# A Hymba-style block on eight cores: the oldest half piece of the past moved into a piece that was half empty

## The chip, the cores and the metric

One Trainium2 chip, 8 cores, each on its own 256 tokens. The metric is the device time in microseconds (us) of the slowest core.

## What is computed

The reference is one layer on x (1 x 2048 x 1024) with a condition c. Cut to what matters here:

```python
mod = silu(c) @ w_ada + b_ada                      # 6 x 1024 modulation values
sh1, sc1, gt1, sh2, sc2, gt2 = split(mod)
h = rms_norm(x, g_pre_mix) * (1 + sc1) + sh1
hq, hf, hi, hgate, pv, aq, ak, av = split(h @ w_in)
mix = concat([hgrn2(hq, hf, hi, hgate), pool(pv), window_attention(aq, ak, av)]) @ w_out
x = x + gt1 * rms_norm(mix, g_post_mix)
h = rms_norm(x, g_pre_ffn) * (1 + sc2) + sh2
x = x + gt2 * rms_norm(conv_ffn(h), g_post_ffn)
```

The recurrence (hgrn2) needs its state from every earlier token: S_t = diag(f_t) S_(t-1) + (1 - f_t) i_t. The attention sees 128 tokens back, the pools 16.

## The kernel before, in words

Every core computes alone. It has a main part of 320 tokens (`MAIN`: its own 256 and the 64 ahead of them) and, for the recurrence's state alone, all 1728 tokens before these, as if all of them existed (masked by a bias where they don't). Matrix products are done in three passes over halves: each float32 operand is split into a high half (ScalarE copies it, `high...`) and a low half (VectorE or GpSimd subtracts, `low...`).

Tokens go in pieces of 128: three for the main part, of which the third, piece 2, holds only 64 tokens (its other 64 columns are set to zero at the start, L408), and `PAST` = 14 for the past, of which the oldest holds 64 that can be real. That is 17 pieces. Four are loaded at the start and kept (`KEPT`: pieces 0 to 3, `high_kept`, `low_kept`); the 13 others pass through the stage buffers. A piece is 24 matmuls of 128x512 (`piece`, L482) that give the forget gates and inputs of its tokens. Its tokens' root mean square comes from sums on TensorE (L516) for the kept pieces and from a second load `xt`, squared on ScalarE (`token_scale`, L792), for the others.

Start (0 to about 60 us): loads in the order of `ORDER`, all on SyncE's queue (stage buffers: six of them, a load waits until the buffer's last content is used up). VectorE forms the modulation values (`modulation`, L1112: one multiply with sum per 128 of the 6144), and with them the scaled weights W (L1133) and H (L1178).

Middle loop (from about 111 us): `for i in range(SLOTS)`, 16 slots, written out for each engine. In slot i TensorE does piece 4 + i (i up to 12), the decay of past piece i - 1 (`past_decay`, L595 and L597), a level of the within-chunk recurrence (i < 6, L544), and one step each of the attention's ten parts: scores in slot x + `ATT`, transposed columns (L567 to L573) in x + `ATT` + 2, values (L588) in x + `ATT` + 3; also the state of past piece i - 2 (L603). VectorE evacuates the piece of the slot before (`past_take`, L1192), forms logs (L1202) and differences (`past_exponent`, L1308), masks and normalises scores (L1316, L1327), adds the attention's low half (L1333), splits the piece two slots ahead (L1141), and does the number of modulations in `ADA_SLOTS`; in slots 8 and 11 the pools' windows (L1380 to L1388). ScalarE does softplus (L873 to L875), keys (L982), the exponentials of the attention, copies of the columns (L970, L971), attention high halves (L977), piece high halves (L825). After the last piece, slots 13 to 15 finish the chain, and ScalarE copies the first weights of the output projection, two in each of slots 13 and 14 (L802).

Output projection: `unit(12)` to `unit(19)`. It first does 36 matmuls of the attention's part (L498), for which all ten attention parts must be there; then the recurrence's output (L714), once VectorE has the five chunk states (L1393, L1398); ScalarE's copies of the pools (L1009), VectorE's splits of them (L1402, L1403), gating (L1412), the root (L811, L812), L1418, and the rest of the units. The low half of unit u is formed on GpSimd where u is odd (L415), on VectorE where it is even (L1125).

## Time and profile before

| | us |
|---|---|
| median of 2 runs | 492.31 (492.18 to 492.45) |
| the profiled execution | 492.29 |
| its span, slowest core (core 7) | 490.5 |
| spans of the eight cores | 488.3 to 490.5 |
| TensorE, VectorE, ScalarE, GpSimd busy | 449.8, 365.6, 270.0, 130.6 |

The time of a run is that of the slowest core. The span is from the first instruction to the last; a run's time is a little longer. PE is TensorE, DVE VectorE, ACT ScalarE, POOL GpSimd, SP SyncE. A number after L is a line of the kernel before; in the changed kernel the same code stands 24 to 60 lines further down.

### The profile page before, as it was taken

The numbers are of one execution on the slowest core, as the hardware profiler recorded it, in microseconds if no ns is written. First come the engines' busy times: TensorE is split into PE (matmuls) and PEld (weight loads), VectorE is DVE, ScalarE is ACT, GpSimd is POOL, SyncE is SP. The second block draws the span as 40 slices with busy tenths as digits, with TensorE's granted clock in tenths as the row PEclk, the third lists the DMA queues.
The fourth block names the chain that finished last, engine by engine and source line by source line (L and its number), as shares of the span: only waits on it lengthen the run. The fifth ranks groups of instructions, "written<-read, shape, count | busy, mean of one in ns | idle before, by whom it ended". The sixth has DMA issues, their size and how long they took to land.

```text
span 490.5 us, 8384 instructions; the slowest of 8 cores (488.3 to 490.5 us)
## 1 busy us (share of the span) xinstructions
PE 449.8 (92%) x3168; PEld 402.8 (82%) x3168; DVE 365.6 (75%) x603; ACT 270.0 (55%) x520; POOL 130.6 (27%) x73
## 2 busy tenths in 40 slices
PE   5799598999999999997998999999999999999992
PEld 4467467998787777875788889999999999899991
DVE  2788747976889888888756875878888887797723
ACT  2625737862656675765527564566665656634421
POOL 2046021000000000000305503444455555444523
PEclk9799999899999999999899999999999999999997
DMA  7993972574756678663824414465555556579802
GB/s 206 338 337 123 279 268 86 154 229 134 256 172 189 176 216 251 175 221 120 286 89 136 165 45 146 130 195 177 176 197 186 171 177 201 169 236 308 286 1 86
DMA packets 26216, 91.88 MB, mean 187 GB/s; under 512 B 3136, under 2 KB 4416, under 8 KB 26048
## 3 DMA queue, kind: packets, MB, share of 16 engines
q1 hardware_dynamic: 26176, 91.35, 58.9%
q8 instruction: 25, 0.41, 0.4%
q14 instruction: 15, 0.12, 0.1%
HBM read 90.29 MB, written 1.05 MB: 186 GB/s over the span
## 4 chain that ended last, share of the span: by engine, by line
PE 54%; DVE 27%; ACT 8%; issue 4%; DMA 4%; SPq 1%; DVEq 1%; POOL 0%; ACTq 0%; POOLq 0%
PE ps L498 33%; PE ps L768 9%; DVE stage L1112 7%; PE ps L482 3%; DMA KEPT_X<-xc 3%; DVE ring L1141 2%; DVE ring L1125 2%; DMA stage<-wada 2%; DVE WP L1133 2%; PE ps L629 1%; DVE pFI L1192 1%; ACT ring L825 1%; ACT ring L802 1%; DVE SM L1327 1%; PE ps L747 1%
## 5 line engine op out<-in xcount | busy, mean ns | idle before, releaser
L415 POOL TENSOR_TENSOR ring<-stage,ring 128x1024 fp32r<-128x1024 f32 x35 | 99.6, 2846 | 273.6 <-ACT ring L802 273.3
L498 PE MATMUL ps<-H,ring 128*128 128x258 f32 (+2 forms) x1248 | 158.1, 289 | 1.9 <-DVE H L1462 1.2
L498 PEld LDWEIGHTS ps<-H,ring 128*128 128x128 f32 x1248 | 155.7, 191 | 3.5 <-issue 2.7
L482 PE MATMUL ps<-WP,ring 128*128 128x512 f32 x408 | 99.9, 402 | 3.3 <-DVE WP L1133 3.3
L802 ACT ACTIVATE ring<-stage 128x1024 fp32r<-128x1024 f32 x82 | 83.7, 1050 | 32.0 <-DMA stage<-wu 14.3
L482 PEld LDWEIGHTS ps<-WP,ring 128*128 128x128 f32 x408 | 77.1, 192 | 21.2 <-issue 5.2
L1125 DVE TENSOR_TENSOR ring<-stage,ring 128x1024 fp32r<-128x1024 f32 x47 | 63.0, 1341 | 16.0 <-ACT ring L802 11.9
L768 PE MATMUL ps<-HID,ring 128*128 128x256 f32 x528 | 64.2, 283 | 1.6 <-DVE HID L1491 1.2
L768 PEld LDWEIGHTS ps<-HID,ring 128*128 128x128 f32 x528 | 63.6, 192 | 2.2 <-DVE HID L1491 1.4
L1112 DVE SCALAR_TENSOR_TENSOR stage<-stage,CT 128x1024 f32<-128x1024 f32 x32 | 46.3, 1446 | 4.6 <-DMA stage<-wada 2.3
L1066 ACT ACTIVATE cv<-ps,PARS 128x256 f32<-128x256 f32 x44 | 24.0, 556 | 16.0 <-PE ps L498 15.4
L1499 DVE TENSOR_TENSOR cv<-cv 128x256 f32<-128x256 f32 x22 | 24.6, 1118 | 4.4 <-ACT cv L1079 3.9
L1484 DVE SCALAR_TENSOR_TENSOR cv<-ps,PARS,cv 128x256 f32<-128x256 f32 x44 | 21.2, 481 | 8.6 <-ACT cv L1066 5.4
L1081 ACT ACTIVATE HID<-cv 128x256 fp32r<-128x256 f32 x22 | 9.2, 418 | 32.2 <-DVE cv L1499 32.2
L1112 DVE SCALAR_TENSOR_TENSOR stage<-stage,ps 128x1024 f32<-128x1024 f32 x16 | 19.5, 1218 | 7.5 <-ACT CT L844 5.0
L1485 DVE SCALAR_TENSOR_TENSOR cv<-ps,PARS,cv 128x256 f32<-128x256 f32 x44 | 21.3, 484 | 1.6
L498 PE MATMUL ps<-H,early 128*128 128x258 f32 x96 | 14.5, 311 | 6.2 <-DVE H L1178 6.2
L498 PEld LDWEIGHTS ps<-H,early 128*128 128x128 f32 x96 | 13.4, 210 | 7.5 <-DVE H L1178 5.5
L1141 DVE TENSOR_TENSOR ring<-stage,ring 128x1024 fp32r<-128x1024 f32 x13 | 15.9, 1224 | 2.3 <-ACT ring L825 1.6
L1491 DVE TENSOR_TENSOR HID<-cv,HID 128x256 fp32r<-128x256 f32 x22 | 9.4, 426 | 10.6 <-ACT HID L1081 10.6
L1026 ACT ACTIVATE tmp<-ps 128x258 f32<-128x258 f32 (+1 forms) x16 | 6.1, 382 | 17.8 <-PEq L776 8.5
L423 POOL TENSOR_TENSOR XM<-KEPT_X,RB 128x1024 f32<-128x1024 f32 x3 | 7.2, 2397 | 27.9 <-ACT RB L812 27.9
(234 smaller groups left out, 584.1 us busy)
## 6 DMA issues: line engine op xcount, KB each, us to landing
stage<-wu SPq DMA_DIRECT2D x86, 512.0 KB, 4.4
stage<-wada SPq DMA_DIRECT2D x48, 512.0 KB, 5.9
stage<-xc SPq DMA_DIRECT2D x13, 512.0 KB, 5.5
stage<-xt SPq DMA_DIRECT2D x13, 512.0 KB, 5.9
W<-wfi SPq DMA_DIRECT2D x4, 512.0 KB, 16.0
KEPT_X<-xc SPq DMA_DIRECT2D x3, 512.0 KB, 9.8
XR<-xr SPq DMA_DIRECT2D x1, 1032.0 KB, 9.9
out<-M SPq DMA_DIRECT2D x4, 256.0 KB, 2.6
```

The lines of the kernel that those rows point to most:

```text
L415: pool.tensor_tensor(lo, raw(it), hi.bitcast(fp32), ALU.subtract).then_inc(s["lo_p"], 1)
L482: ins = mm(ps[:, bank(it), :], x[:, a, k, :], WP[:, z, k, :], start=(k == 0 and not a and not z), stop=(k == KD - 1 and z == 1))
L498: ins = mm(ps[:, bank(it), 0:n], w[:, a, k, :], rhs(z, k), start=(k == 0 and not a and not z), stop=(k == KD - 1 and z == 1))
L768: ins = mm(ps[:, to, 0:OWN], split_of(("w", u))[:, a, b % 8, :], HID[:, z, k, :], start=(k == 0 and not a and not z), stop=(k == NFF - 1 a ...
L802: act.activation(next(halves_of(it)), raw(it), ACT.Copy).then_inc(s["hi_w"], 1)
L1066: act.activation(cv[:, u % 4, :], ps[:, bank(it), 2:EXT], ACT.Identity, scale=pcol("conv_w")[:, 2 * 2 * NFF + blk:2 * 2 * NFF + blk + 1], ...
L1112: stt(raw(it), raw(it), 1.0, c_act, ALU.mult, ALU.mult, accum_out=MOD[:, i:i + 1]).then_inc(s["mod_done"], 1)
L1125: tt(lo, raw(it), hi.bitcast(fp32), ALU.subtract).then_inc(s["lo_v"], 1)
L1141: tt(lo, raw(it), hi.bitcast(fp32), ALU.subtract).then_inc(s["lo_y"], 1)
L1484: step(stt(y, ps[:, bank(it), 1:EXT - 1], tap(1), y, ALU.mult, ALU.add))
L1485: stt(y, ps[:, bank(it), 0:EXT - 2], tap(0), y, ALU.mult, ALU.add).then_inc(s["conv_done"], 1)
L1499: tt(cv[:, (2 * j) % 4, :], cv[:, (2 * j) % 4, :], cv[:, (2 * j + 1) % 4, :], ALU.mult).then_inc(s["prod"], 1)
```

## The change

- Piece 2 gets the 64 oldest tokens in its empty half: their x is loaded at the start, as `OLD_X` (512 KB, the whole oldest piece, of which 64 columns are used), after modulation block 10. ScalarE copies its high half and squares it, VectorE forms its low half; the memset of the empty half goes. The sum of squares covers 512 columns, not 448. The evacuation of piece 2 gets one more instruction, into `OZ`.
- The oldest piece is no longer one of the loop's: 12 pieces pass through it, not 13; with the piece go its two loads (x and xt), its split, its evacuation and its token scale. Its softplus, logs, decay, difference, keys and state remain, over 64 partitions, in slots 12 to 14.
- The loop has 15 slots, not 16. `ATT` is 1: each attention part is a slot earlier. The windows are in slots 7 and 10.
- The loop does 17 modulations, not 20. One of the other three stands after the gating in the output projection, two ahead of the low half of unit 16, with the sum of the modulation values (`other_modulations`) behind them. Their loads stand behind that of unit 15.
- The weight copies for the output projection stand in ScalarE's slots 12 and 13, VectorE's low halves in slots 13 and 14.

```diff
@@ constants and tables @@
+OWN_PIECES = PIECES - 1
+OLDEST = PAST - 1
+COLS = KWIN + CH
-ATT = 2
-SLOTS = max(PAST - 1, ATT + 2 * NC) + 3
+ATT = 1
+SLOTS = PAST + 1
-ADA_SLOTS = (1, 1, 1, 1, 1, 2, 2, 2, 1, 2, 2, 1, 2, 1)
+ADA_SLOTS = (1, 1, 1, 1, 1, 2, 2, 1, 2, 2, 1, 2)
+ADA_MIX = len(ADA_LATER) - ADA_EARLY - sum(ADA_SLOTS)
-WINDOW_SLOTS = (8, 11)
+WINDOW_SLOTS = (7, 10)
@@ start @@
-            step(pool.memset(ring[:, MAINP - 1, :, :, CH:].bitcast(fp32), 0.0))
+            act.wait_ge(s["old_loaded"], 16)
+            act.activation(split_of(("x", MAINP - 1))[:, 0, :, CH:P], old_x, ACT.Copy).then_inc(s["hi_old"], 1)
+            act.activation(SQ[:, :, KWIN:COLS], old_x, ACT.Square).then_inc(s["sq_x"], 1)
+                    dve.wait_ge(s["hi_old"], 1)
+                    tt(lo, old_x, hi.bitcast(fp32), ALU.subtract).then_inc(s["lo_old"], 1)
@@ evacuation of piece 2 (vector) @@
+                if p == MAINP - 1:
+                    old = past_rows(OLDEST)
+                    stt(OZ[old, :], ps[old, bank(it), 0:256], rsp[old, p:p + 1], bias_fi[old, 0:256], ALU.mult, ALU.add)\
+                        .then_inc(s["f_main"], 1)
@@ loop, tensor @@
-                if 0 <= i - 1 < PAST:
+                if 0 <= i - 1 < OLDEST - 1:
                     past_decay(i - 1)
-                if 0 <= i - 2 < PAST:
+                if 0 <= i - 2 < OLDEST - 1:
                     past_state(i - 2)
+                if i == OLDEST - 1:
+                    past_decay(i)
+                if i == OLDEST:
+                    past_decay(i)
+                    past_state(i - 1)
@@ loop, scalar @@
-                if 0 <= i - 2 < PAST:
+                if 0 <= i - 2 < OLDEST - 2:
                     past_keys(i - 2)
+                if i == OLDEST - 1:
+                    past_keys(i - 1)
+                    past_softplus(OLDEST)
+                if i == OLDEST:
+                    past_keys(i - 1)
...
+                if i == OLDEST:
+                    past_keys(i)
-                elif i < PAST + 1:
+                elif i < PAST:
                     for u in range(2):
-                        high(U_OUT + 2 * (i + KEPT - PIECES) + u)
+                        high(U_OUT + 2 * (i + KEPT - OWN_PIECES) + u)
@@ loop, vector @@
+                if i in (OLDEST - 1, OLDEST):
+                    past_exponent(i - 1)
...
+                if i == OLDEST - 1:
+                    past_logs(OLDEST)
...
+                if i == OLDEST:
+                    past_exponent(i)
-                if i == PAST:
-                    other_modulations()
-                if i >= PAST:
-                    low(U_OUT + 2 * (i - PAST))
+                if PAST - 1 <= i < PAST + 1:
+                    low(U_OUT + 2 * (i - PAST + 1))
@@ output projection, vector @@
             dve.wait_ge(s["o_gated"], 2)
+            modulation(ADA_LATER[-ADA_MIX])
...
+            for i in ADA_LATER[1 - ADA_MIX:]:
+                modulation(i)
+            other_modulations()
```

VectorE from the last evacuation of a piece to the two low halves ahead of the projection, before. OZ and pFI hold gates and inputs of a past piece, pL its logs, MIXA the attention's output; MOD, GP and AB are modulation values, ring the split weights.

```order
L1192 SCALAR_TENSOR_TENSOR pFI<-ps,rsp,bias_fi 128x512
L1308 TENSOR_TENSOR pFI<-ps,pFI 128x256
L1333 TENSOR_TENSOR MIXA<-ps,MIXA 128x2x64
L1202 SCALAR_TENSOR_TENSOR pL<-pFI,pT 128x256
L1112 SCALAR_TENSOR_TENSOR stage,MOD<-stage,CT 128x1024
L1308 TENSOR_TENSOR pFI<-ps,pFI 128x256
L1333 TENSOR_TENSOR MIXA<-ps,MIXA 128x2x64
L1338 TENSOR_TENSOR MOD<-MOD,PARS 128x24
L1339 TENSOR_TENSOR GP<-MOD,PARS 128x8
L1340 SCALAR_TENSOR_TENSOR AB<-MOD,PARS 128x8
L1341 COPY AB<-MOD 128x8
L1125 TENSOR_TENSOR ring<-stage,ring 128x1024
```

After:

```order
L1239 SCALAR_TENSOR_TENSOR pFI<-ps,rsp,bias_fi 128x512
L1359 TENSOR_TENSOR pFI<-ps,pFI 128x256 x2
L1384 TENSOR_TENSOR MIXA<-ps,MIXA 128x2x64
L1249 SCALAR_TENSOR_TENSOR pL<-pFI,pT 128x256
L1249 SCALAR_TENSOR_TENSOR pL<-OZ,pT 64x256
L1359 TENSOR_TENSOR pFI<-ps,pFI 128x256
L1384 TENSOR_TENSOR MIXA<-ps,MIXA 128x2x64
L1359 TENSOR_TENSOR OZ<-ps,OZ 64x256
L1169 TENSOR_TENSOR ring<-stage,ring 128x1024
L1384 TENSOR_TENSOR MIXA<-ps,MIXA 128x2x64
L1169 TENSOR_TENSOR ring<-stage,ring 128x1024
```

Two differences and the logs of the half piece come directly behind the last evacuation; the modulation, and the four instructions of `other_modulations`, are gone from here.

ScalarE over the same stretch, before (PT holds transposed attention columns, pT the softplus):

```order
L873 ACTIVATE pT<-pFI 128x256
L874 ACTIVATE pT<-pT 128x256
L875 ACTIVATE pT<-pT,ones 128x256
L982 ACTIVATE pFI<-pFI,CONS 128x256
L802 ACTIVATE ring<-stage 128x1024 x2
L970 ACTIVATE PT<-ps 128x256
L971 ACTIVATE PT<-ps 64x256
L977 ACTIVATE MIXA<-ps 128x2x64
L982 ACTIVATE pFI<-pFI,CONS 128x256
L802 ACTIVATE ring<-stage 128x1024 x2
L977 ACTIVATE MIXA<-ps 128x2x64
L982 ACTIVATE pFI<-pFI,CONS 128x256
```

After:

```order
L1019 ACTIVATE pFI<-pFI,CONS 128x256 x2
L910 ACTIVATE pT<-OZ 64x256
L911 ACTIVATE pT<-pT 64x256
L912 ACTIVATE pT<-pT,ones 64x256
L834 ACTIVATE ring<-stage 128x1024 x2
L1007 ACTIVATE PT<-ps 128x256
L1008 ACTIVATE PT<-ps 64x256
L1014 ACTIVATE MIXA<-ps 128x2x64
L1019 ACTIVATE pFI<-pFI,CONS 128x256
L1019 ACTIVATE OZ<-OZ,CONS 64x256
L834 ACTIVATE ring<-stage 128x1024 x2
L1014 ACTIVATE MIXA<-ps 128x2x64
```

The half piece's softplus and the first two weight copies stand ahead of the last copy of the columns (PT), the second two ahead of the last attention part; before, the last columns had the first two copies ahead of them, and the last attention part the second two.

SyncE's loads at the start, before:

```order
L373 DMA LAST_X<-xc 128x1024
L373 DMA KEPT_X<-xc 128x1024
L388 DMA stage<-wada 128x1024 x2
L371 DMA W<-wfi 128x1024
L388 DMA stage<-wada 128x1024 x2
```

After:

```order
L394 DMA LAST_X<-xc 128x1024
L394 DMA KEPT_X<-xc 128x1024
L411 DMA stage<-wada 128x1024
L396 DMA OLD_X<-xc 128x1024
L411 DMA stage<-wada 128x1024
L392 DMA W<-wfi 128x1024
```

OLD_X stands between two modulation blocks, behind the last kept piece.

## Rows read from the trace of the kernel before

**Rows 1.** first line of the page

```profile
span 490.5 us, 8384 instructions; the slowest of 8 cores (488.3 to 490.5 us)
```

**Rows 2.** busy time by stretch: us, PE, PEld, DVE, ACT, POOL, PEclk, DMA, GB/s

```profile
119.00:165.50 46.50, 43.15 (x311) 35.16 (x307) 41.27 (x78) 27.99 (x71) 0.00 (x0) 1.00 0.55 174
165.50:230.00 64.50, 64.03 (x343) 49.96 (x340) 55.08 (x126) 41.11 (x117) 0.00 (x0) 1.00 0.67 202
230.00:242.70 12.70, 8.98 (x84) 6.62 (x84) 8.80 (x18) 8.21 (x17) 4.69 (x2) 0.87 0.83 261
...
233.00:236.00 3.00, 2.94 (x16) 1.92 (x17) 1.99 (x4) 2.82 (x5) 0.07 (x1) 0.69 0.95 258
```

**Rows 3.** VectorE in order of time, the loop's evacuations: start us, us, instruction

```profile
131.10 0.75 DVE L1192 SCALAR_TENSOR_TENSOR pFI<-ps,rsp,bias_fi 128x512 f32<-128x512 f32 x1
...
138.70 0.75 DVE L1192 SCALAR_TENSOR_TENSOR pFI<-ps,rsp,bias_fi 128x512 f32<-128x512 f32 x1
...
148.17 0.75 DVE L1192 SCALAR_TENSOR_TENSOR pFI<-ps,rsp,bias_fi 128x512 f32<-128x512 f32 x1
...
177.16 0.75 DVE L1192 SCALAR_TENSOR_TENSOR pFI<-ps,rsp,bias_fi 128x512 f32<-128x512 f32 x1 [0.26 <-DVE stage L1112]
...
185.85 0.75 DVE L1192 SCALAR_TENSOR_TENSOR pFI<-ps,rsp,bias_fi 128x512 f32<-128x512 f32 x1 [0.26 <-DVE stage L1112]
...
231.37 0.75 DVE L1192 SCALAR_TENSOR_TENSOR pFI<-ps,rsp,bias_fi 128x512 f32<-128x512 f32 x1 [0.26 <-DVE stage L1112]
```

**Rows 4.** VectorE in order of time, end of the loop and projection

```profile
241.03 2.76 DVE L1125 TENSOR_TENSOR ring<-stage,ring 128x1024 fp32r<-128x1024 f32 x1
...
244.40 2.57 DVE L1398 SCALAR_TENSOR_TENSOR SS<-SS,EB,DS 128x128 f32<-128x128 f32 x8
...
259.58 1.23 DVE L1125 TENSOR_TENSOR ring<-stage,ring 128x1024 fp32r<-128x1024 f32 x1 [3.22 <-ACT ring L802]
```

**Rows 5.** TensorE in order of time, last piece to projection

```profile
221.45 5.78 PE L482 MATMUL ps<-WP,ring 128*128 128x512 f32 x24
...
232.82 0.70 PE L595 MATMUL ps<-pL,TRI 128*128 128x256 f32 x2 [2.78 <-DVE pFI L1308]
...
233.88 1.26 PE L588 MATMUL ps<-PT,VA 128*64 128x128 f32 x8
...
238.46 0.93 PE L588 MATMUL ps<-PT,VA 128*64 128x128 f32 x8 [0.20 <-DVE MIXA L1333]
...
242.74 4.67 PE L498 MATMUL ps<-MIXA,ring 128*128 128x258 f32 x36
...
251.18 1.31 PE L733 MATMUL ps<-QT,CONS 128*128 128x320 f32 x4 [0.82 <-DVE GT L1412]
```

**Rows 6.** ScalarE in order of time, end of the loop

```profile
232.15 0.42 ACT L873 ACTIVATE pT<-pFI 128x256 f32<-128x256 f32 x1 [1.27 <-DVE pFI L1192]
...
233.86 1.99 ACT L802 ACTIVATE ring<-stage 128x1024 fp32r<-128x1024 f32 x2
237.18 0.38 ACT L970 ACTIVATE PT<-ps 128x256 f32<-128x256 f32 x1 [1.33 <-PE ps L573]
...
237.73 0.26 ACT L977 ACTIVATE MIXA<-ps 128x128 fp32r<-128x128 f32 x1
```

**Rows 7.** GpSimd in order of time, end of the loop

```profile
240.36 2.35 POOL L415 TENSOR_TENSOR ring<-stage,ring 128x1024 fp32r<-128x1024 f32 x1 [2.08 <-ACT ring L802]
```

**Rows 8.** busy time by stretch, the start (columns as in rows 2)

```profile
20.00:40.00 20.00, 19.82 (x75) 13.99 (x75) 16.36 (x24) 6.30 (x13) 8.47 (x5) 0.94 0.98 329
40.00:45.00 5.00, 5.00 (x24) 4.14 (x23) 4.44 (x5) 1.06 (x1) 4.82 (x2) 1.00 0.01 4
```

**Rows 9.** DMA issues from 6.0 to 6.4 us: KB each, us to landing

```profile
stage<-wada SPq DMA_DIRECT2D x1, 512.0 KB, 13.2
```

**Rows 10.** VectorE in order of time, the start

```profile
20.30 1.21 DVE L1112 SCALAR_TENSOR_TENSOR stage<-stage,ps 128x1024 f32<-128x1024 f32 x1
```

**Rows 11.** ScalarE in order of time, the start

```profile
19.03 1.04 ACT L819 ACTIVATE SQ<-KEPT_X 128x1024 f32<-128x1024 f32 x1
```

More of the change, by code:

```diff
@@ L72 @@
 ADA_EARLY = 4
-ADA_SLOTS = (1, 1, 1, 1, 1, 2, 2, 2, 1, 2, 2, 1, 2, 1)
-assert ADA_EARLY + sum(ADA_SLOTS) == len(ADA_LATER)
+ADA_SLOTS = (1, 1, 1, 1, 1, 2, 2, 1, 2, 2, 1, 2)
+ADA_MIX = len(ADA_LATER) - ADA_EARLY - sum(ADA_SLOTS)
 GATE_AFTER = {u: ADA_LAST[(u - U_DOWN - 4) // 2] if (u - U_DOWN - 4) // 2 < KD else None for u in range(U_DOWN + 4, UNITS)}
 ada_of_slot = lambda i: ADA_LATER[ADA_EARLY + sum(ADA_SLOTS[:i]):ADA_EARLY + sum(ADA_SLOTS[:i + 1])]
-ORDER = [("ada", 8), ("ada", 9), ("m", 0), ("m", 1), ("f", 0), ("m", 2), ("m", 3), ("ada", 10), ("ada", 11), ("f", 1),
+ORDER = [("ada", 8), ("ada", 9), ("m", 0), ("m", 1), ("f", 0), ("m", 2), ("m", 3), ("ada", 10), ("o", 0), ("ada", 11), ("f", 1),
          ("ada", 12), ("ada", 13), ("f", 2), ("ada", 14), ("ada", 15), ("f", 3), ("ada", 0), ("ada", 1), ("w", 0),
@@ L84 @@
 for _i in range(PAST):
-    ORDER += [("x", KEPT + _i + 2)] if KEPT + _i + 2 < PIECES else []
-    ORDER += [("t", KEPT + _i)] if KEPT + _i < PIECES else []
+    ORDER += [("x", KEPT + _i + 2)] if KEPT + _i + 2 < OWN_PIECES else []
+    ORDER += [("t", KEPT + _i)] if KEPT + _i < OWN_PIECES else []
     ORDER += [("ada", i) for i in ada_of_slot(_i)]
-ORDER += [("w", u) for u in range(U_OUT, U_UP + 4)]
+ORDER += [("w", u) for u in range(U_OUT, U_OUT + 4)] + [("ada", i) for i in ADA_LATER[-ADA_MIX:]]
+ORDER += [("w", u) for u in range(U_OUT + 4, U_UP + 4)]
 ORDER += [("w", u) for u in range(U_UP + 4, U_DOWN + 4)]
@@ L171, in hymba_core @@
         st = sb("st", [P, 2, 6, 2])
+        OZ = sb("OZ", [P, 256])
         ssp = sb("ssp", [P, PIECES])
         rsp = sb("rsp", [P, PIECES])
-        RB = sb("RB", [P, KWIN])
+        RB = sb("RB", [P, COLS])
         EB = sb("EB", [P, 2, NC])
@@ L262, in hymba_core @@
         at.close()
+        at = ExitStack()
+        OLD_X = sb("OLD_X", [P, KD, P], fp32, at)
+        at.close()
         AQ = sb("AQ", [P, AH // 2, NC, 2, CH])
@@ L360, in split_with, with past_rows, past_z, past_i @@
             return U_UP + 2 * j + 4, U_UP + 2 * j + 5
+        def past_rows(i):
+            return slice(CH, P) if i == OLDEST else slice(0, P)
+        def past_z(i):
+            return OZ[CH:P, :] if i == OLDEST else pFI[:, i % 3, 0:256]
+        def past_i(i, cols):
+            return V[CH:P, MAINP - 1, cols] if i == OLDEST else pFI[:, i % 3, 256:512][:, cols]
         block = ctx.enter_context(nc.Block())
@@ L373, in _ @@
                     sp.dma_start(raw_kept(i), xc[i]).then_inc(s[f"kept{i}"], 16)
+                elif kind == "o":
+                    sp.dma_start(OLD_X[:].rearrange("p k n -> p (k n)"), xc[MAINP + OLDEST]).then_inc(s["old_loaded"], 16)
                 elif kind == "c":
@@ L513, in _ @@
                 piece(p, range(2))
-            pe.wait_ge(s["sq_x"], KEPT)
+            pe.wait_ge(s["sq_x"], KEPT + 1)
             for k in range(KD):
-                ins = mm(ps[:, 5, 0:KWIN], ones[:], SQ[:, k, :], start=(k == 0), stop=(k == KD - 1))
+                ins = mm(ps[:, 5, 0:COLS], ones[:], SQ[:, k, :], start=(k == 0), stop=(k == KD - 1))
             ins.then_inc(s["stat_mm"], 1)
@@ L523, in _ @@
                     for p in range(KEPT):
-                        at_ = kept_columns(p)
-                        ins = mm(ps[0:at_.stop - at_.start, 5, KWIN + p:KWIN + p + 1], RB[:, at_], ident[:, 0:1], start=True, stop=True)
+                        ins = mm(ps[:, 5, p:p + 1], RB[:, KEPT_AT[p]:KEPT_AT[p] + P], ident[:, 0:1], start=True, stop=True)
                     ins.then_inc(s["r_mm"], 1)
@@ L596, in past_decay @@
                 pe.wait_ge(s["plog"], i + 1)
-                mm(ps[:, 4, 0:256], TRI[:, 0, :], pL[:, i % 3, :], start=(i == 0), stop=True, skip_group_check=True)\
+                r = past_rows(i)
+                mm(ps[:, 4, 0:256], TRI[r, 0, :], pL[r, i % 3, :], start=(i == 0), stop=True, skip_group_check=True)\
                     .then_inc(s["pb_mm"], 1)
@@ L869, in past_softplus @@
             def past_softplus(i):
-                act.wait_ge(s["pfi"], i + 1)
+                r = past_rows(i)
+                if i == OLDEST:
+                    act.wait_ge(s["f_main"], MAINP + 1)
+                else:
+                    act.wait_ge(s["pfi"], i + 1)
                 if i:
                     act.wait_ge(s["plog"], i)
-                step(act.activation(pT[:], pFI[:, i % 3, 0:256], ACT.Abs))
-                step(act.activation(pT[:], pT[:], ACT.Exp, scale=-1.0))
-                act.activation(pT[:], pT[:], ACT.Ln, bias=ones[:, 0:1]).then_inc(s["psp"], 1)
+                step(act.activation(pT[r, :], past_z(i), ACT.Abs))
+                step(act.activation(pT[r, :], pT[r, :], ACT.Exp, scale=-1.0))
+                act.activation(pT[r, :], pT[r, :], ACT.Ln, bias=ones[r, 0:1]).then_inc(s["psp"], 1)
             def evac(u, dst, signal):
@@ L1165, in _ @@
                         low_kept(p)
+                    hi, lo = (split_of(("x", MAINP - 1))[:, z, :, CH:P] for z in range(2))
+                    dve.wait_ge(s["hi_old"], 1)
+                    tt(lo, old_x, hi.bitcast(fp32), ALU.subtract).then_inc(s["lo_old"], 1)
             def shifts(g):
```

56 lines of the change are left out of this document (31 added, 25 removed).

## The prediction

> **What bounds the kernel now.** I read the page's first lines, then the busy time by stretch, then the engines' rows in order of time for the middle loop, its end and the first 60 us. The profiled execution took 492.29 us, its span is 490.5 [rows 1], 1.8 less; the median of the two runs is 492.31, so a sum made on this trace stands for the median. A measurement of this kernel tells 2%, 9.8 us, from no change.
>
> The stretches show that the middle loop changes hands [rows 2]. From 119 to 165.5 us TensorE is busy 43.15 of 46.50 us and VectorE 41.27. From 165.5 to 230 TensorE has 64.03 of 64.50 and VectorE 55.08, but VectorE's rows there touch one another except for gaps of 0.2 us between an instruction and its own semaphore. From 230 to 242.7 both are down (8.98 and 8.80 of 12.70): no piece is left, and a chain passes VectorE, TensorE and ScalarE in turn. I take VectorE as the clock of the loop: TensorE had finished its last full slot at about 230 and stood 2.78 us until VectorE released it at 232.82 [rows 5].
>
> **The loop, from VectorE's takes.** Each slot has one evacuation of a past piece, L1192, so their distances are slots [rows 3]. A slot with a level and no attention takes 138.70 - 131.10 = 7.60 us; with level and attention 148.17 - 138.70 = 9.47; one of the plain later slots 185.85 - 177.16 = 8.69. Attention now begins a slot earlier, the window work and the modulations move up by one, and the last take is that of slot 12. The slots between the first take and the last thus lose one of 7.60 and one of 8.69 and gain one of 9.47: -6.82 us. The last take comes at 231.37 - 6.82 = 224.55; call this T.
> TensorE can follow. It loses a piece of 24 matmuls (5.78 us) [rows 5] and gains in slots 1 to 5 a score, a transpose and a value step; counted through by its own rows it is done with slot 11 near 223, and is next needed at T + 1.45. If it were the clock, the loop would shrink by 230.0 - 223.2 = 6.8 us, the same.
>
> **The end.** Here the new order is longer. Between T and the projection VectorE, ScalarE and TensorE do, by the rows of the old end:
> - T + 0.97: difference of past 10; T + 1.45 TensorE's decay 11, two matmuls, 1.1 us (232.82 to 233.88) [rows 5]; T + 2.65 difference 11, attention part 7, logs 12 at T + 3.2 to 3.6.
> - ScalarE: softplus 12 from T + 0.8 (as 232.15 after 231.37) to T + 2.2, keys 10, keys 11 to T + 3.6, then the softplus of the old half piece, three instructions of some 0.45 us, to T + 5.0, and only then two weight copies, 1.99 us, to T + 7.0 [rows 3, 6].
> - The copies of the probability columns and attention part 8 stand behind these: 0.55 us to the start of L977 and 0.26 of its own (237.18, 237.73, 237.99) [rows 6], T + 7.9. VectorE adds its part, T + 8.2.
> - TensorE: value step 9 in 0.93 us [rows 5], state 11, decay 13: T + 10.6. VectorE's difference 13 to T + 11.1, ScalarE's keys 13 to T + 11.6, two more weight copies to T + 13.6, attention part 9 to T + 13.9, VectorE to T + 14.2. TensorE starts the projection at T + 14.25 = 238.80.
> In the old end the same distance was 242.74 - 231.37 = 11.37 us [rows 3, 5]. So the end costs +2.88, and of the 6.82 us 3.94 are left. What is late next is the weight copies ahead of the last attention parts on ScalarE, not the past pieces. The bounds of this term: nothing (the chain is as long as before) and +5 (each of the two waits behind a pair of copies bites by a further us).
>
> **Handing over to the projection.** VectorE's low half for unit 14 starts at T + 14.2, while GpSimd begins the one for unit 15 at T + 13.65, right after ScalarE's last copy. The old trace shows what that does: the low half at 241.03 took 2.76 us, the one at 259.58 only 1.23 [rows 4]; the long one began while GpSimd was at its own (240.36 to 242.71) [rows 7] and ended 1.1 us after it, as if it had stood till then. I let VectorE stand until T + 16.0; low half to 17.1; the states, 2.57 us [rows 4] and some 0.5 for the first, to T + 20.2. TensorE has 36 matmuls to cover that (4.67 us) [rows 5], but ScalarE's copies of the pool and VectorE's four splits come behind the states: +1.4 us on the unit that waits for them, of which 0.8 comes out of a wait that was there ahead of 251.18 [rows 5]. The first of the three modulations stands where VectorE waits for ScalarE's root; the other two and four small instructions (2.6 + 0.8 us, estimated from the full-width 1.23) go into a gap of 3.22 us ahead of the low half of unit 16 [rows 4] and stick out by about 0.2. I take +0.75 in all. Bounds: 0, if GpSimd and VectorE miss each other, and 1.7, if both waits show in full.
> By the Trainium skill (SBUF — State Buffer, section "Who interferes with whom") a VectorE instruction with two SBUF inputs and a GpSimd instruction that reads SBUF exclude each other for the whole instruction. The 2.76 us agree; without the rule this term would be 0.2.
>
> **The start.** The DMA engines are 98% busy at 329 GB/s from 20 to 40 us [rows 8]. The new load of 512 KB stands behind block 10, which landed 13.2 us after its issue at 6.05, thus at 19.3 [rows 9]. 0.524 MB at 329 GB/s is 1.6 us: it lands at 20.9, and block 11 at 22.3. ScalarE is done with piece 3 at 20.07 [rows 11], waits, and copies the half piece in about 0.6 us (half of a whole one's 1.04); VectorE, which began block 10 at 20.30 [rows 10], waits till 21.5, forms the low half in about 0.7 (half of 1.23, and its start) and begins block 10 at 22.25. From there to 58 us VectorE's chain (modulations, the split of W, shifts, H) has no slack: loads ask for buffers that it frees. So +1.95. Bounds: 0, if the load is taken up by the time when the DMA engines stand (0.01 busy from 40 to 45) [rows 8], and 2.6. Three edits count as nothing: the sum of squares is a seventh wider, and ends before ScalarE, held by the split of W, asks for it; the half piece's evacuation stands where VectorE next waits for ScalarE's softplus; the memset that goes ran before any data had landed. Without cover the first two would cost about 0.9 and 0.5 us, an estimate from their columns.
>
> **Sum:** 492.29 - 6.82 + 2.88 + 0.75 + 1.95 = 491.05. I say 491.0.
>
> **Rivals.**
> - The end is no longer than before: ScalarE's two copies then find free time and the take is followed by 11.37 us. For it: ScalarE was busy only 8.21 of 12.70 us [rows 2]. Against it: the order in which they stand. 492.29 - 6.82 + 0.75 + 1.95 = 488.2.
> - The start costs nothing, since VectorE, not DMA, sets its pace past 22 us. For it: the DMA engines stand from 40 to 45 us [rows 8]. Against it: VectorE itself stands still for this load. 491.05 - 1.95 = 489.1.
> - Slower: TensorE's clock. After it had stood 2.78 us, its value step took 1.26 us at 233.88, against 0.93 at 238.46 [rows 5]; the granted clock was 0.69 between 233 and 236 [rows 2], part of it at 1.2 GHz in place of 2.4. Now it stands from about 223.2 to 226.0 and again 2 us at T + 6.3. If the 36 matmuls of the projection are slowed as that value step was, they cost 4.67 x (1.26 / 0.93 - 1) = 1.7 us more, and some 3 us of decays and value steps on the chain before them 1.1: 491.05 + 2.8 = 493.9. It decides from the point where the lower clock still holds at T + 14. Against it: in the old trace it had recovered before 239.
> [...]
> - The change does what it says in any case: 24 matmuls and two loads leave the loop, by its order.
>
> **How the numbers follow.** The forecast holds 45%, the unlengthened end 25%, the free start 13%, the slow clock 17%. Ends of the terms: best -6.8 + 0.3, 486; worst -6.4 + 5 + 1.7 + 2.6, 495.2. Eight in ten lie between 487.0 and 494.5. All four cases are within 2% of the time before, so: within 2% 0.96, and 0.02 on each side.
>
> **What would show it.** In the new profile: a first take in the loop some 2 us later than 123.51, and VectorE's wait for the old half piece near 20 us; eleven slots, not twelve, between the first and the last take, 101 us; 14.2 us from the last take to the 36 matmuls of the projection, with ScalarE's weight copies just ahead of the last attention parts; the granted clock beside it. I am wrong in the end if the 36 matmuls begin 11 to 12 us after the last take, in the start if block 10 is not later, and in the whole loop if the takes lie no closer than before.

## The result and the profile after

The changed kernel took 494.4 us (median of 23 runs) beside 492.97 for the kernel before (22 runs on the same chip): ratio 1.0031, 95% interval 1.0017 to 1.0046. It is 0.3% slower, where 0.26% faster was forecast. The time lies in the range (487.0 to 494.5) and within 2%, but on the other side of no change. In some executions of every kernel the cores of a die, or two of them, run some per cent longer at a lower clock; the ratios leave such executions out, which leaves one of warm_all and so no ratio for it, and the traces of warm_all (cores 0 and 1) and warm_start (cores 2 and 3) are of such executions.

The profiled execution took 494.0 us. The first line of its page, and the cores' own spans and granted clocks:

```profile
span 492.2 us, 8325 instructions; the slowest of 8 cores (487.5 to 492.2 us)
```
```profile
core 0: 490.4 us, clock 0.968
core 1: 492.2 us, clock 0.962
...
core 3: 487.5 us, clock 0.979
...
core 5: 491.6 us, clock 0.965
core 6: 491.6 us, clock 0.965
```

All cores do the same work, and their spans roughly follow their clocks. The cores' mean span is 489.1 us before and the slowest core's 490.9 (27 executions, taken later beside the first experiments); after, 490.4 and 492.8 (21). So of +1.9 us, 1.2 are in the mean of the cores and 0.7 come from a wider spread, of which the slowest core makes the time. (The ratio, against before's executions of the same batch, makes it +1.5 us.)

The loop did what was forecast. A take is VectorE's evacuation of a loop piece. The first and the last on core 1 (rows 3 have the last of before):

```profile
122.00 0.74 DVE L1239 SCALAR_TENSOR_TENSOR pFI<-ps,rsp,bias_fi 128x512 f32<-128x512 f32 x1
...
223.14 0.75 DVE L1239 SCALAR_TENSOR_TENSOR pFI<-ps,rsp,bias_fi 128x512 f32<-128x512 f32 x1 [0.26 <-DVE stage L1156]
```

101.14 us lie between them; 231.37 - 123.51 = 107.86 did before (core 7). The end of the loop did not. TensorE of core 1, to be read beside [rows 5]:

```profile
224.59 0.70 PE L618 MATMUL ps<-pL,TRI 128*128 128x256 f32 x2 [3.25 <-DVE pFI L1359]
225.13 0.59 PE L621 MATMUL ps<-pL,TRI 128*128 128x256 f32 x2
226.53 1.44 PE L611 MATMUL ps<-PT,VA 128*64 128x128 f32 x8 [0.81 <-DVE MIXA L1384]
...
232.49 1.45 PE L611 MATMUL ps<-PT,VA 128*64 128x128 f32 x8 [0.81 <-DVE MIXA L1384]
...
242.31 6.48 PE L522 MATMUL ps<-MIXA,ring 128*128 128x258 f32 x36
```

The first decay after the wait of 3.25 us still runs at the old pace, then the matmuls take a third to three quarters longer: a value step 1.44 us where one of before took 1.26 and, recovered, 0.93 [rows 5]; the 36 matmuls 6.48 for 4.67. The stretches of this core (columns as in rows 2) show the clock:

```profile
165.50:220.00 54.50, 54.10 (x290) 42.25 (x287) 46.46 (x107) 34.31 (x97) 0.00 (x0) 1.00 0.63 202
223.00:230.00 7.00, 4.54 (x21) 3.32 (x22) 2.55 (x6) 5.35 (x10) 0.00 (x0) 0.71 0.55 167
230.00:242.30 12.30, 11.44 (x72) 7.69 (x72) 4.26 (x6) 4.10 (x9) 4.45 (x2) 0.50 0.18 50
242.30:249.00 6.70, 6.70 (x42) 6.61 (x41) 5.56 (x14) 0.84 (x2) 0.24 (x1) 0.70 0.97 282
```

0.50 is 1.2 GHz, and it holds all the way to the 36 matmuls. In [rows 2] the end had 0.87 (core 7). On core 3 the clock is back to 0.90 from 230:

```profile
230.00:238.00 8.00, 6.81 (x71) 4.27 (x69) 2.56 (x6) 3.46 (x7) 2.42 (x2) 0.90 0.10 14
```

and its 36 matmuls begin at 238.05, 15.65 us after its last take at 222.40. So there are two sorts of core: 0, 2, 3, 4 and 7 need 15.65 to 15.98 us from the last take to the projection, and 1, 5 and 6 need 19.17 or 19.18. The forecast was 14.25, before it was 11.30 to 12.23.

ScalarE of core 1 (rows 6 before), and VectorE and GpSimd at the handover (rows 4 and 7):

```profile
228.22 2.00 ACT L834 ACTIVATE ring<-stage 128x1024 fp32r<-128x1024 f32 x2
230.13 0.36 ACT L1007 ACTIVATE PT<-ps 128x256 f32<-128x256 f32 x1
...
237.58 0.50 ACT L1019 ACTIVATE OZ<-OZ,CONS 64x256 f32<-64x256 f32 x1 [4.90 <-DVE OZ L1359]
238.11 2.00 ACT L834 ACTIVATE ring<-stage 128x1024 fp32r<-128x1024 f32 x2
```
```profile
240.52 3.10 DVE L1169 TENSOR_TENSOR ring<-stage,ring 128x1024 fp32r<-128x1024 f32 x1
243.77 0.42 DVE L1448 TENSOR_TENSOR SS<-ps,CONS 128x256 f32<-128x256 f32 x1
```
```profile
240.19 2.35 POOL L437 TENSOR_TENSOR ring<-stage,ring 128x1024 fp32r<-128x1024 f32 x1 [7.55 <-ACT ring L834]
```

The copies stand where the forecast had them. But with TensorE at half its clock the first pair is done about when the transposes are: ScalarE goes from it to the probability columns without a gap, and it is VectorE and ScalarE that then wait for TensorE (4.90 us ahead of 237.58). VectorE's low half again takes 3.10 us while GpSimd is at its own.

The start, VectorE of core 1 (before: 20.30 [rows 10]):

```profile
21.17 0.69 DVE L1212 TENSOR_TENSOR ring<-OLD_X,ring 128x512 fp32r<-128x512 f32 x1 [1.17 <-ACT ring L883]
21.78 1.21 DVE L1156 SCALAR_TENSOR_TENSOR stage<-stage,ps 128x1024 f32<-128x1024 f32 x1
```

Block 10 is later by 1.48 us, 1.77 in the mean of the cores (21.79 for 20.02). Further on VectorE has long rows in both kernels. Before, core 7, with the stretch (columns as in rows 2):

```profile
33.69 2.38 DVE L1157 TENSOR_TENSOR MOD<-MOD,PARS 128x2 f32<-128x2 f32 x1
36.11 1.21 DVE L1158 SCALAR_TENSOR_TENSOR AB<-MOD,PARS 128x2 f32<-128x2 f32 x1
38.20 4.82 DVE L1133 SCALAR_TENSOR_TENSOR WP<-W,AB,WP 128x512 fp32r<-128x512 f32 x2 [0.88 <-ACT WP L831]
```
```profile
33.00:44.00 11.00, 11.00 (x50) 9.05 (x50) 9.94 (x7) 3.52 (x7) 10.60 (x6) 1.00 0.59 201
```

After, core 1:

```profile
35.35 2.25 DVE L1202 SCALAR_TENSOR_TENSOR AB<-MOD,PARS 128x2 f32<-128x2 f32 x1
...
38.48 3.72 DVE L1177 SCALAR_TENSOR_TENSOR WP<-W,AB,WP 128x512 fp32r<-128x512 f32 x2 [0.87 <-ACT WP L863]
...
44.87 2.20 DVE L1219 TENSOR_TENSOR AB<-MOD,PARS 128x2 f32<-128x2 f32 x1
```

At the last piece of H, near 60 us, the mean delay is 0.86 us (60.86 for 60.00). At the V, KDT matmuls (V times KDT, in slot 0 behind its piece) it is 0.23, in this pair of executions. But the cores of one execution differ there by 3 us. The six traced kernels below with the changed start and no fillers in it (after, warm_after, copies_late, warm_late, warm_late_low, mods_in_loop) have a mean of 116.14, the three with the old one (before, warm_before, warm_before2) 115.04: +1.1. So the start costs 0.2 to 1.1 us, and these traces don't settle it more closely.

Means over the eight cores of the profiled executions, in us. "Loop" runs from the V, KDT matmuls to the last take, "end" from there to the 36 matmuls, "projection" from there to its last matmul. The last two columns are the 36 matmuls alone (part of the projection) and the clock over the end.

| kernel | V, KDT | loop | end | projection | done at | the 36 | clock |
|---|---|---|---|---|---|---|---|
| before | 115.59 | 114.39 | 11.68 | 30.30 | 271.96 | 4.67 | 0.78 |
| after | 115.82 | 108.07 | 17.07 | 32.07 | 273.03 | 5.42 | 0.70 |
| warm_after | 116.47 | 108.08 | 14.46 | 32.06 | 271.07 | 4.82 | 1.00 |
| warm_before | 114.29 | 114.41 | 11.87 | 30.67 | 271.24 | 5.04 | 0.95 |
| warm_before2 | 115.23 | 114.37 | 11.29 | 30.31 | 271.20 | 4.67 | 1.00 |
| copies_late | 116.00 | 108.08 | 16.69 | 31.44 | 272.20 | 5.03 | 0.73 |
| warm_late | 116.45 | 108.08 | 13.17 | 31.22 | 268.93 | 4.58 | 1.00 |
| warm_late_low | 115.86 | 108.06 | 13.29 | 30.90 | 268.11 | 4.59 | 1.00 |
| mods_in_loop | 116.22 | 108.03 | 19.33 | 32.32 | 275.91 | 6.61 | 0.81 |
| load_alone | 115.63 | 114.38 | 11.52 | 30.31 | 271.84 | 4.67 | 0.82 |
| warm_all_before | 115.32 | 114.39 | 11.30 | 30.30 | 271.31 | 4.67 | 1.00 |
| warm_all_after | 115.67 | 108.08 | 15.17 | 31.78 | 270.70 | 5.06 | 0.94 |

The change in these terms: +0.23 - 6.32 + 5.39 + 1.77 = +1.07, near the +1.2 of the cores' mean spans (with 1.1 for the start it would be +1.9). The rest of the kernel is unchanged.

### The profile page after: what moved, and what is told of

Same layout as the page of the kernel before. It is cut to its first block and busy times, and to the rows that moved or that the text cites. A ratio compares the mean times of both kernels' runs of the same rounds, so it can differ in the third digit from the quotient of the medians.

```text
span 492.2 us, 8325 instructions; the slowest of 8 cores (487.5 to 492.2 us)
## 1 busy us (share of the span) xinstructions
PE 451.9 (92%) x3144; PEld 402.0 (82%) x3144; DVE 365.9 (74%) x603; ACT 269.1 (55%) x515; POOL 129.9 (26%) x72
## 5 line engine op out<-in xcount | busy, mean ns | idle before, releaser
L506 PE MATMUL ps<-WP,ring 128*128 128x512 f32 x384 | 95.0, 405 | 2.4 <-DVE WP L1177 2.4
L506 PEld LDWEIGHTS ps<-WP,ring 128*128 128x128 f32 x384 | 73.0, 193 | 19.8 <-issue 4.4
L1169 DVE TENSOR_TENSOR ring<-stage,ring 128x1024 fp32r<-128x1024 f32 x47 | 64.7, 1377 | 11.5 <-ACT ring L834 7.4
L522 PE MATMUL ps<-MIXA,ring 128*128 128x258 f32 x96 | 14.7, 312 | 2.1 <-DVE ring L1169 2.1
L522 PEld LDWEIGHTS ps<-MIXA,ring 128*128 128x128 f32 x96 | 13.8, 216 | 2.7 <-issue 1.8
```

The lines of the kernel that those rows point to most:

```text
L506: ins = mm(ps[:, bank(it), :], x[:, a, k, :], WP[:, z, k, :], start=(k == 0 and not a and not z), stop=(k == KD - 1 and z == 1))
L522: ins = mm(ps[:, bank(it), 0:n], w[:, a, k, :], rhs(z, k), start=(k == 0 and not a and not z), stop=(k == KD - 1 and z == 1))
L1169: tt(lo, raw(it), hi.bitcast(fp32), ALU.subtract).then_inc(s["lo_v"], 1)
```

## The experiments

**Does the clock make the end longer?** TensorE is given matmuls of ones (128 columns) whose results nothing uses, at the places where it waits; nothing else moves. In warm_after 12 stand ahead of decay 11 and 3 ahead of each of value steps 8 and 9:

```diff
+            def warm(n, item):
+                claim(item)
+                for _ in range(n):
+                    mm(ps[:, bank(item), 3 * P:4 * P], ones[:], ones[:], start=True, stop=True)
...
+                if i == OLDEST - 1:
+                    warm(12, ("w", U_OUT))
...
+                if i == OLDEST - 1:
+                    warm(3, ("w", U_OUT))
+                if i == OLDEST:
+                    warm(3, ("w", U_OUT))
```

> The changed kernel with 12, 3 and 3 small matmuls of ones (128x128, about 0.24 us each at full clock) put on TensorE ahead of decay 11, value step 8 and value step 9, where it stood 3.25, 0.81 and 0.81 us. Clock theory: the stand brings the lower clock (0.50 granted from about 228 us in the changed kernel, on three of eight cores until 246), and that makes the chain after the last evacuation long; with the fillers the granted clock stays at 1.00 to the projection, the distance from the last evacuation (T) to the 36 matmuls of the projection falls from 15.6 to 19.2 us to about 14.3 on every core, the 36 matmuls take 4.67 us everywhere, and the time falls by 2.5 to 4.5 us against the changed kernel, so to 0.994 to 0.998 of the kernel before. Rival, order: the chain is long because of what stands in it, the clock only follows; then the distance stays over 15.6 us and the time is that of the changed kernel or worse by the fillers (0 to 1 us).

Measured: ratio 0.9984 [0.9971, 0.9996], 492.2 us. All eight cores have a granted clock of 1.00 over the end, and each takes 14.46 to 14.48 us from the last take to the projection; the 19.2 and the 15.7 are gone. TensorE of core 1:

```profile
225.46 0.70 PE L618 MATMUL ps<-pL,TRI 128*128 128x256 f32 x2 [0.59 <-DVE pFI L1370]
...
227.39 0.93 PE L611 MATMUL ps<-PT,VA 128*64 128x128 f32 x8
...
232.26 0.93 PE L611 MATMUL ps<-PT,VA 128*64 128x128 f32 x8 [1.32 <-DVE MIXA L1395]
...
238.47 4.82 PE L522 MATMUL ps<-MIXA,ring 128*128 128x258 f32 x36 [0.39 <-DVE MIXA L1395]
```

So 2.6 of the changed end's 17.07 us are the clock's. The old end, at full clock too, takes 11.29 (warm_before2, below): the longer walk is 3.2 us, and of the end's +5.39 the clock makes the other 2.2, since it cost the old end 0.4 already. At full clock the waits forecast for ScalarE's copies appear: 1.32 us ahead of 232.26. Adding work to the bounding engine made the kernel faster by 0.5%.

**The same in the kernel before**, 11 matmuls ahead of decay 12:

```diff
+                if i == PAST - 1:
+                    warm(11, ("w", U_OUT + 1))
```

> The kernel before with 11 such fillers ahead of decay 12, where TensorE stood 2.78 us. Clock theory: the kernel before pays the same thing in small: its distance from last evacuation to projection, 11.3 us on four cores and 11.9 to 12.2 on the four with the lower clock longer, becomes about 11.1 on all, and the time falls by 0.2 to 1.0 us. Rival (order): no change beyond 0.2 us.

Measured: 1.0005 [0.9991, 1.0019]. Four cores kept 1.00 and took 11.28 us; on the others the clock fell a few microseconds later, after a wait of 1.80 us ahead of state 13, and they took 12.45 (on core 5 the 36 matmuls behind took 6.38). Closing one gap moved the loss to the next. warm_before2 closes both (8 more matmuls ahead of state 13):

```diff
+                if i - 2 == PAST - 1:
+                    warm(8, ("w", U_OUT + 1))
```

> The kernel before with 11 matmuls of ones (128 columns) ahead of decay 12 and 8 more ahead of state 13, whose results nothing uses: the two places at which TensorE stood for 2.8 and 1.8 us at the loop's end. Clock theory: the granted clock stays 1.00 on all cores from 222 to 246 us, the distance from the last take to the 36 matmuls is 11.3 us on every core (11.7 in the mean before), these take 4.6 to 4.8 us, and the ratio is 0.996 to 0.999; the changed kernel with its fillers (0.9984) then isn't clearly faster than the old one with fillers, and the removed slot itself brings nearly nothing. Rival: the clock isn't what set the old kernel's time either; the ratio stays at 1.000 to 1.001.

Measured: 0.9973 [0.9959, 0.9988]; 11.29 us and a clock of 1.00 on every core, 4.67 for the 36 matmuls. As expected. The old kernel loses 0.3% to the clock at this place, the changed one 0.5%.

**ScalarE's weight copies**, moved behind attention parts 8 and 9, without fillers and with those of warm_after:

```diff
                 if i == OLDEST:
+                    high(U_OUT)
+                    high(U_OUT + 1)
                     past_keys(i)
...
-                elif i < PAST:
-                    for u in range(2):
-                        high(U_OUT + 2 * (i + KEPT - OWN_PIECES) + u)
+                if i == OLDEST + 1:
+                    high(U_OUT + 2)
+                    high(U_OUT + 3)
```

> The changed kernel with ScalarE's weight copies moved behind attention parts 8 and 9 (the first two after keys 12, the second two after attention part 9). Order theory (my prediction's own): the two pairs of 1.99 us stand in front of the chain; the distance T to projection falls by 2 to 4 us and the time by 2 to 3 us. Clock theory: at the lower clock TensorE reaches these points as late as ScalarE does (transposes end at T + 7, ScalarE is free at T + 7; on full-clock cores TensorE waits only 0.38 us ahead of the 36 matmuls), so the distance falls by 0 to 0.5 us, and the time stays within 0.5 us of the changed kernel.

> Both: fillers and late copies. If the clock hides the copies, then with the clock held the late copies are worth 1 to 2 us more: distance 12.3 to 13.3 us, and the time 1 to 2 us under that of the fillers alone, 0.991 to 0.995 of the kernel before. If the copies never mattered, it equals the fillers alone.

Measured: copies_late 1.0025 [1.0006, 1.0044], not told apart from the change (1.0031); warm_late 0.9923 [0.9906, 0.9941], 489.2 us. The end is 13.17 to 13.19 us on every core of warm_late, 1.29 less than in warm_after, and 16.69 for 17.07 without fillers, where two cores still took 19.17 and 19.18. ScalarE of warm_late, core 1:

```profile
230.33 0.38 ACT L1018 ACTIVATE PT<-ps 128x256 f32<-128x256 f32 x1 [0.37 <-PE ps L596]
...
231.66 0.51 ACT L1030 ACTIVATE pFI<-pFI,CONS 128x256 f32<-128x256 f32 x1 [0.52 <-DVE pFI L1372]
232.07 1.99 ACT L845 ACTIVATE ring<-stage 128x1024 fp32r<-128x1024 f32 x2
```

At full clock it now waits for the transposes (0.37 us) instead of coming to them late, and the copies fill what was idle. The copies are on the path only if TensorE is at its full clock; at 1.2 GHz they are hidden behind it. Together the two edits are worth 1.08% of the change's time, alone 0.47% and 0.06%.

**The modulations, undone.** All three in the middle loop again:

```diff
-ADA_SLOTS = (1, 1, 1, 1, 1, 2, 2, 1, 2, 2, 1, 2)
+ADA_SLOTS = (1, 1, 1, 1, 1, 2, 2, 1, 2, 2, 1, 2, 1, 2)
...
-            modulation(ADA_LATER[-ADA_MIX])
...
-            for i in ADA_LATER[1 - ADA_MIX:]:
-                modulation(i)
```

> The changed kernel with one part undone: the three last modulations stand in slots 12 (one) and 13 (two) of the middle loop, where VectorE waits for TensorE, and none in the output projection. Theory (as in the prediction's handover term): in the projection the second and third modulation stick out by about 0.2 us of the 0.75 us, so the last unit of the projection ends 0.2 to 0.6 us closer to its 36 first matmuls (31.5 us on cores at full clock in the changed kernel), and in slot 13 the modulations (2.6 us) fit VectorE's waits of 3 to 5 us. Ratio to the kernel before 1.002 to 1.004, thus no difference from the changed kernel (1.003). Rival 1: the modulations in the projection carry most of the handover (over 1 us): ratio below 1.001. Rival 2: in the loop they delay a difference or a take and cost 0.5 to 1.5 us: ratio over 1.005.

Measured: 1.0077 [1.0055, 1.0099]: slower than the change by 0.46%, rival 2. I had counted VectorE's idle time and not what stands behind the modulations. VectorE and TensorE of core 1:

```profile
238.67 1.23 DVE L1156 SCALAR_TENSOR_TENSOR stage<-stage,CT 128x1024 f32<-128x1024 f32 x1
...
240.05 1.23 DVE L1156 SCALAR_TENSOR_TENSOR stage<-stage,CT 128x1024 f32<-128x1024 f32 x1
...
241.43 3.27 DVE L1169 TENSOR_TENSOR ring<-stage,ring 128x1024 fp32r<-128x1024 f32 x1
244.85 0.29 DVE L1384 TENSOR_TENSOR MIXA<-ps,MIXA 128x128 fp32r<-128x128 f32 x1
```
```profile
245.19 7.31 PE L522 MATMUL ps<-MIXA,ring 128*128 128x258 f32 x36 [3.83 <-DVE MIXA L1384]
```

The two modulations and the low half, met by GpSimd's, end just before the last attention part, for which TensorE waits 3.83 us. And on this core, whose clock was 1.00 from 237 to 243 us, it is 0.50 after that wait, from 245 to 249: the 36 matmuls take 7.31 us. A part of the clock's price is seen here without any filler. Behind the 36 matmuls the projection took 32.32 - 6.61 = 25.7 us, against 26.7 in the changed kernel and 25.6 before, so the modulations there may stick out by up to 1.0 us, not 0.2; the slow 36 matmuls also hide the states in this run, which leaves that open.

**The start's load alone**, in the kernel before, with ScalarE waiting for it:

```diff
+                elif kind == "o":
+                    sp.dma_start(OLD_X[:].rearrange("p k n -> p (k n)"), xc[PIECES - 1]).then_inc(s["old_loaded"], 16)
...
             high_kept(3)
+            act.wait_ge(s["old_loaded"], 16)
```

> The kernel before with one thing added: the load of the half piece (512 KB) in the same place of SyncE's queue as in the changed kernel, and ScalarE waits for it after piece 3. Theory of the prediction: block 11 and all that follows come 1.6 to 2 us later and VectorE has no slack to 58 us, so the last take comes 1.5 to 2 us later and the ratio is 1.003 to 1.004. Theory now, after the changed kernel's trace: the delay at block 10 is taken up again before the V, KDT matmuls (115.6 us), since they came only 0.2 us later there; so these matmuls move by 0 to 0.5 us and the ratio is 1.000 to 1.001.

Measured: 1.0011 [0.9996, 1.0027], V, KDT matmuls at 115.63 for 115.59. The run holds the load and ScalarE's wait, but not VectorE's wait and low half: block 10 came no later (20.04 us for 20.02 in the mean). Block 11 came 1.07 us later (22.46 for 21.39), and that was still so at the last piece of H (61.00 for 60.00). The interval shuts out a loss of 1.95 us by the load, not one of 1 us, and the V, KDT matmuls of three executions with the old start lie at 114.29, 115.23 and 115.59. So a full 1.95 us is unlikely, but that the start costs nothing isn't shown either.

**GpSimd and VectorE at the handover.** warm_late, with the low halves of units 15 and 17 on VectorE too:

```diff
-            return u < 2 or (u >= U_OUT and u % 2 == 1 and u != U_UP + 3)
+            return u < 2 or (u >= U_OUT and u % 2 == 1 and u not in (U_OUT + 1, U_OUT + 3, U_UP + 3))
...
+                    if i == PAST - 1:
+                        low(U_OUT + 1)
...
+            low(U_OUT + 3)
             dve.wait_ge(s["mix_ready"], 2)
```

> The changed kernel with fillers and late weight copies (ratio 0.9923), and with the low halves of units 15 and 17 formed by VectorE, so that GpSimd forms none from 230 to 255 us. Theory (GpSimd and VectorE exclude each other there, as the handover term says): the low half of unit 14 falls from 2.48 to 1.2 us, the states from 4.02 to 2.6, the states end 1.5 us sooner, and from the first of the 36 matmuls to the projection's end it is 29.7 us in place of 31.2; ratio 0.989. Rival: VectorE's own 2.5 us for the two low halves, and its wait chain ahead of unit 16, take it back; 30.8 to 31.5 us and ratio 0.991 to 0.994.

Measured: 0.9919 [0.989, 0.9948], from two executions; the projection takes 30.90 us for 31.22, or for 31.05 to 31.10 on the seven cores of warm_late that are alike, and the end takes 0.12 longer. VectorE of warm_late, core 3:

```profile
233.21 2.48 DVE L1182 TENSOR_TENSOR ring<-stage,ring 128x1024 fp32r<-128x1024 f32 x1
...
237.87 4.02 DVE L1466 SCALAR_TENSOR_TENSOR SS<-SS,EB,DS 128x128 f32<-128x128 f32 x8
```

VectorE and TensorE of warm_late_low, core 3:

```profile
232.23 2.59 DVE L1182 TENSOR_TENSOR ring<-stage,ring 128x1024 fp32r<-128x1024 f32 x2
...
235.18 1.22 DVE L1182 TENSOR_TENSOR ring<-stage,ring 128x1024 fp32r<-128x1024 f32 x1
236.54 0.42 DVE L1463 TENSOR_TENSOR SS<-ps,CONS 128x256 f32<-128x256 f32 x1
237.00 2.56 DVE L1468 SCALAR_TENSOR_TENSOR SS<-SS,EB,DS 128x128 f32<-128x128 f32 x8
```
```profile
253.77 1.68 PE L522 MATMUL ps<-MIXA,ring 128*128 128x258 f32 x12 [1.64 <-DVE ring L1182]
```

Two low halves now take 2.59 us where one took 2.48, and the states 2.56 us for 4.02: with GpSimd idle they don't stand. The Trainium skill (SBUF — State Buffer, section "Who interferes with whom") calls this an exclusive lock, and the trace agrees. But TensorE waits 1.64 us for the low half of a later unit, as it did in warm_late: the time was not won, it went into the next waits of VectorE's own chain. The rival's 30.8 to 31.5 us holds.

**The start's fillers.** In warm_late_low four cores reached the V, KDT matmuls at 116.6 to 117.8 us and had a clock of 0.50 around 60 and 88 us, after waits of 1.9 to 2.1 us; the other four kept theirs through waits of 1.3 to 2.1 us and came at 113.9 to 115.2. Four kernels have fillers there: warm_all (on warm_late_low), warm_all_before (on warm_before2), warm_all_after (on warm_after) and warm_start (on the change itself).

```diff
+                if g >= 2:
+                    for _ in range(7):
+                        mm(ps[:, bank(("w", 0)), 3 * P:4 * P], ones[:], ones[:], start=False, stop=True, skip_group_check=True)
...
                 if u == U_AQ:
+                    warm(7, ("w", u + 1))
```

> The changed kernel with the end's fillers, late weight copies and VectorE's low halves (ratio 0.9919), and with matmuls of ones also at the start: 7 ahead of each of the last two groups of the first two units (TensorE waits 2.1 and 2.0 us for H there) and 7 ahead of the transposes of V (a wait of 2.0 us). Clock theory: in the run without them the four cores whose V, KDT matmuls came at 116.6 to 117.8 us had a granted clock of 0.50 at 58 to 62 and 85 to 90 us, the other four, at 113.9 to 115.2, had little or none; with them all eight come at 113.8 to 115.2, the slowest core's span falls from 487.3 to about 485, and the ratio is 0.986 to 0.989. Rival: another cause makes those cores late (DMA), the spread of 2 to 4 us stays, ratio 0.991 to 0.993.

> The kernel before with fillers at the start (the same three places) and at the loop's end (ahead of decay 12 and state 13). The granted clock should be 1.00 from 55 to 120 us and from 220 to 250 on all cores, the V, KDT matmuls at 113.5 to 115 us on each, and the last take at 228 to 229: ratio 0.991 to 0.994. It is the partner of the next run. Rival: the spread at the start isn't the clock's, ratio 0.996 to 0.998 as without the start's fillers.

> The changed kernel with fillers at the same places of the start and at its loop's end (ahead of decay 11 and of value steps 8 and 9), copies and low halves as in the change. Against the kernel before with fillers this is the change alone, at the full clock. By the prediction's terms, as far as measured: loop -6.3 to -6.8, end 14.46 - 11.29 = +3.2, handover +0.9 to +1.7, start +0.2: -1.4 to -2.2 us, so a ratio lower by 0.003 to 0.0045 than that of the run before (if that is 0.992, then 0.988). Rival: the change is worth nothing also at full clock, since the two kernels with fillers at the end alone stood at 0.9984 and 0.9973: the same ratio as its partner within 0.0015.

> The changed kernel with the start's fillers alone. The V, KDT matmuls come at 114 to 115.2 us on all cores (115.8 in the mean, 117.5 on the latest without them). In the changed kernel the cores that were early there (114.3 to 115.1) lost the clock longer at the end: three of four took 19.2 us from the last take to the projection. If that depends on the moment at which a core comes to the end, most cores now take 19.2 and the ratio stays at 1.000 to 1.003 although the start is faster; if not, it is 0.997 to 1.000.

Measured: warm_all_before 0.9968 [0.9957, 0.9979], warm_all_after 0.9978 [0.9965, 0.9991], warm_start 1.0063 [1.0049, 1.0078]. warm_all took 488.1 us in its one comparable execution, its cores' spans 485.0 to 486.3. The expectation was half right: the spread shrinks (V, KDT at 115.2 to 116.5 in warm_all), but the cores that had kept their clock became later, and the mean stayed (115.81 us for 115.86, and 115.81 in warm_start for 115.82). Some cores still lost the clock between 54 and 60 us, as core 6 of warm_start:

```profile
56.00:58.00 2.00, 2.00 (x13) 2.00 (x12) 1.71 (x5) 0.81 (x2) 0.00 (x0) 0.59 1.07 309
58.00:60.00 2.00, 2.00 (x12) 2.00 (x11) 1.68 (x4) 1.90 (x3) 0.00 (x0) 0.56 0.95 307
```

warm_start is outside both of its cases. With the start evened out, the ends took 16.0 to 20.1 us (17.61 in the mean, 17.07 without); it is at least no cure. What decides on a core between 16 and 20 us is not settled, nor why this kernel is slower than the change.

Side by side, warm_all_after and warm_all_before don't show the change's gain: 0.9978 and 0.9968. In warm_all_after cores 3 and 7 lost the clock in spite of the fillers (17.14 and 17.47 us), and the slowest core makes the time. On its six other cores the terms are +0.10 (start), -6.31 (loop), 14.46 - 11.30 = +3.16 (end), and +1.42 in the projection (31.5 - 30.3 = +1.2 on five of them): -1.6 us. That the change is worth about 1.6 us at full clock is thus read from rows; no time has shown it. With fillers in the end alone it is no better: 0.9984 for the changed kernel and 0.9973 for the old one, where three cores of warm_after lost the clock in the projection (32.9 us for 31.5). So the clock explains what the changed end lost, and not all of why the change gained nothing.

## Why the prediction was wrong

- **The loop**, -6.82 forecast: -6.72 from take to take on the cores compared, -6.32 from the V, KDT matmuls on, in all cores (the first take comes 0.4 us further behind them). VectorE as the clock of the loop was right.
- **The end**, +2.88: near as a walk at full clock (14.46 us measured with fillers, 14.25 forecast; +3.2 against the old end at full clock), wrong as a forecast of the kernel, +5.39 in the mean. This is the step that failed: it took TensorE's durations at full clock from the recovered part of the old end, although the prediction itself had seen 0.69 there. The lower clock (0.50 from 226 to 246 us on core 1) made the end 1.2 to 4.7 us longer, from core to core, than it is in warm_after, where the clock held.
- **The rival "TensorE's clock"** is what happened, and it had 17%. Its reason against, "in the old trace it had recovered before 239", held on five cores (on core 3 the clock was back at 232) and not on three; what differs between them isn't shown. Its point of decision (the lower clock still holds at T + 14) was met on three cores of eight. Its size, 2.8 us, was near the mean (2.6 in the end, 0.6 in the 36 matmuls) and too small for those three: 4.7 in the end (19.17 against 14.46), and 1.6 in the 36 matmuls. The slowest core makes the time, so the three count. That its total, 493.9, comes so near the measured 494.4 is in part luck: it holds 1.95 us for the start.
- **Weight copies are late next**: only at full clock. On core 1 it was TensorE.
- **The handover**, +0.75: +1.2 on cores at full clock (31.5 for 30.3), +1.77 in the mean. The exclusion came as forecast (3.10 us for a low half). The modulations' 0.2 is the likely short part.
- **The start**, +1.95: +0.23 in the pair compared, up to +1.1 over all traces, so too large by 0.8 at least. Block 10 was late nearly as forecast (1.77 us in the mean), but "VectorE's chain has no slack" was false. In the old trace VectorE lost 6.7 us between 33 and 44 us in three rows that took 2.38, 1.21 and 4.82 us where such rows take 0.16, 0.16 and 1.41 elsewhere, while GpSimd was busy 10.60 of these 11 us. After, the long rows lost 6.4. The old trace also had waits for DMA there, 1.11 us on core 7 and 0.43 in the mean of the cores; after, they are gone. That gives back part of the delay by 60 us (0.86 us are left); what takes up more of it between there and 116 us isn't shown. I did not look at those rows. The rival "the start costs nothing" is neither shown nor shut out. The marker named for the start, a first take 2 us later, can't be read off one core: it came at 122.00 on core 1, earlier than 123.51, since the cores differ by up to 3 us at the loop's entry; in the mean of the cores it came 0.6 us later.
- In the pair compared the forecast had 2.5 us too little for the end, 1.0 too little for the handover, 0.5 too much gain in the loop, and 1.7 too much for the start: it was off by 2.3 us in the mean of the cores and a further 0.7 by the spread. The start's error hid a part of the end's. That the time lies in the range at all is luck: with a start of 1.95 us in place of the 0.2 to 1.1 that it cost, it would have been 495.2 or more.
